# A hand-written list of steps laid in a new order, and the set-up operations of VectorE wait only for the producer they read

## The chip, the cores and the metric

The kernel runs on eight cores of one Trainium2 chip. Each core has one row of the batch and all weights; nothing is exchanged. The metric is the device time of the slowest core in microseconds, as the median of several executions.

## The reference, cut to what matters

One decoder layer over x of 8 x 2048 x 1024, depth 1, followed by a final norm. A core computes for its 2048 x 1024 rows:

```
h = rms_norm(x, g_mix);  z = h @ w_in + b_in      # 1024 -> 512 + 1024 + 1024 + 1024
u_a, u_b = z[:, :512], z[:, 512:1536]
gate_a, gate_b = sigmoid(z[:, 1536:2560]), sigmoid(z[:, 2560:])
y_a = s5(u_a)        # 32 groups, 64 complex states each: a scan, gelu, z * sigmoid(z @ w_glu + b)
y_b = rglru(u_b)     # causal conv of width 4; r, i = sigmoid(block-diagonal products);
                     # a = exp(-8 r softplus(-lam)); h_t = a h_(t-1) + sqrt(1 - a^2) i x_t
x = x + (gate_a * (y_a @ w_a_out) + gate_b * (y_b @ w_b_out)) @ w_o
h2 = rms_norm(x, g_ffn)
x = x + (silu(h2 @ w_gate) * (h2 @ w_up)) @ w_down        # hidden 2816
x = x + sigmoid(rms_norm(x, g_ple_gate) @ w_ple_gate + b) * rms_norm(p @ w_ple, g_ple)
out = rms_norm(x, g_final)
```

The S5 branch needs tables that depend on lam, dt, B and C alone (powers of exp(lam dt) up to 16, cosines and sines by which the complex scan is turned into two real ones, B and C scaled). The kernel computes them itself at its start.

## The kernel before, in words

The sequence is cut into four blocks of 512 tokens. Activations lie transposed (features on partitions, 512 tokens along the free axis), so a matmul is 128 x 128 by 128 x 512. The dense weights (63 slabs of 128 x 2048) come as f32 and are cast to bf16 by POOL's DMAs into nine slots (L757); SP stores a bf16 copy and fetches the slabs of the later blocks from it.

**One list for all engines.** `order()` builds a list of 978 steps, such as ("ub", 0, 3): kind, block, index. Every engine walks the whole list and issues its own part of each step, so the list gives the order of each in-order queue: TensorE, VectorE, ScalarE, POOL and SP. Between engines stand semaphores: one pair for each PSUM bank (`fill_of`, `drain_of`), and counters such as conv_v, lru_v, lru_a, a3_done, ud_p. Banks (`bank_table`) and weight slots (`slab_table`) are dealt out in the order of the list. The list has two hand-written parts: `OPENING`, block 0 up to its gates and the first transposes of block 1, and `BESIDE[b]`, which lays the steps of block b + 1 beside the dense products of block b. Its slots are M0 to M7 (merge), W0 to W3 (w_o), F2 to F21 (the 22 column pairs of the FFN), D0 to D13 (down product) and P0 to P3 (PLE gate).

**Kinds of steps, with the lines of the profile:**

- xl loads x (SP). xq squares a row tile (ScalarE L1146) and takes the root (POOL L762, L764). xs scales (VectorE L1428, waits for xq and for the gains). xt transposes (TensorE L865, evicted by ScalarE L1092).
- ua, ub, g0, h0, pa0, mg0 are products for the branches' inputs, the gates a and b and the merge (TensorE L858, evicted at L1092 or by VectorE). The eviction of ub i waits for the convolution before the last.
- lc is the convolution of one feature tile (VectorE L1438 to L1444). ri makes the gates r and i (TensorE L890, two tanh evictions at L1092). For an even tile the evictions wait for POOL's casts of the pair before, since they write the same buffers.
- lt multiplies (VectorE L1450) and waits for ri's second eviction. lg and lq (ScalarE L1177 to L1187) make exp, relu and square root for two tiles, with changes of the function table. le (VectorE L1458 products, L1462 scans, two of each) ends the recurrence of two tiles; in block 0 POOL casts the result (L817), from block 1 on VectorE does (L1470).
- sxm (TensorE L951) makes the states' inputs of half the groups in two banks, sxa (VectorE L1485 to L1489) turns and so drains them, sxb scans, sxc (L1509 to L1519) turns back, sxd writes the states (L1524 to L1527). sym (TensorE L965, L970) makes two outputs y; sya adds u's share, for which POOL makes a product first (L829, then VectorE L1532); syb is the gelu (ScalarE L1190). ut and zt transpose small tiles (L923, L935). zt 1 needs syb 2 and 3, and glm (TensorE L858, gated by gle on VectorE L1535) needs zt 1.
- k1, k2, k3, k4, k6 and lam make the tables (VectorE, helpers at L1264 to L1285, and ScalarE); k5 is TensorE's part. k1 begins with an Exp on ScalarE (L1101); k6's two halves make C's table (`s_out`) for sym.

**Helpers of the set-up.** Each operation of VectorE in k1 to k6 adds one to the semaphore set_v and begins with `chain()`, which waits until set_v has reached the number of all set-up operations issued so far.

## Time and profile before

| | |
|---|---|
| median of three executions | 1106.66 us (1103.04 to 1107.26) |
| profiled execution, its own time | 1102.95 us |
| its span, slowest core | 1101.4 us (the eight: 1096.7 to 1101.4) |
| mean clock granted to TensorE, by core | 0.964 to 0.967 of full speed |
| TensorE busy | 90% of the span |
| VectorE, ScalarE, POOL busy | 59%, 48%, 13% |

The span is the time between the first and the last instruction on the slowest core; the device time lies 1.5 us above it. A busy share is an average over the whole span. The clock granted is given in the table of windows as a share of 2.4 GHz (0.5 is 1.2 GHz). A timeline row gives the start, the busy time of a run of like instructions (from the start of the first to the end of the last), and in brackets the idle time of that engine before it with what ended it.

### The profile page before, as it was taken

The page shows a single profiled execution, that of the slowest core. Times are in us where ns is not written, and L with a number is a line of the kernel's source. Part 1 is how long each engine was busy: PE and PEld are TensorE (multiplying, and loading weights), DVE is VectorE, ACT ScalarE, POOL GpSimd, SP SyncE. Part 2 cuts the span into 40 slices and gives each one's busy share as a digit, 9 for nine tenths or more (in the row PEclk, how much of TensorE's full clock was granted, in tenths as well). Part 3 has the DMA queues.
Part 4 walks back from the last instruction along what each step waited for, and adds up shares of the span by engine and source line. Part 5 has one row for each costly group of instructions (what it writes and reads, how often), then busy time and mean ns, then how long its engine had stood idle before and what let it go on. Part 6 is the DMA issues. An engine that isn't in the chain of part 4 may idle for free.

```text
span 1101.4 us, 18751 instructions; the slowest of 8 cores (1096.7 to 1101.4 us)
## 1 busy us (share of the span) xinstructions
PE 991.8 (90%) x6016; PEld 483.9 (44%) x6016; DVE 653.2 (59%) x988; ACT 524.8 (48%) x754; POOL 145.4 (13%) x278
## 2 busy tenths in 40 slices
PE   1737959998998989999999999999999999999995
PEld 1224424553443444456444444464444444644442
DVE  4798876526785674856685556647865563411145
ACT  3465664336656463246676552256773432311124
POOL 5110322211111220020011110010000110100011
PEclk9866969999999999999999999999999999999998
DMA  9999899999997629759985649745444477455431
GB/s 203 217 186 169 131 135 241 250 194 226 192 178 230 200 101 285 224 121 235 230 236 154 201 133 276 262 118 189 137 132 146 152 228 249 134 193 154 115 106 77
DMA packets 75839, 202.07 MB, mean 183 GB/s; under 512 B 24416, under 2 KB 26592, under 8 KB 75744
## 3 DMA queue, kind: packets, MB, share of 16 engines
q1 hardware_dynamic: 63216, 159.21, 45.2%
q0 software_dynamic: 11952, 40.80, 25.0%
q8 instruction: 52, 0.85, 0.3%
q10 hardware_dynamic: 576, 0.85, 0.3%
q14 instruction: 43, 0.35, 0.1%
HBM read 203.62 MB, written 43.78 MB: 225 GB/s over the span
## 4 chain that ended last, share of the span: by engine, by line
PE 71%; DVE 10%; issue 8%; ACT 7%; DMA 2%; POOL 1%; DVEq 0%; SPq 0%; ACTq 0%; POOLq 0%
PE ps L858 40%; PE ps L1040 7%; PE ps L1050 5%; PE ps L1013 5%; PE ps L1078 4%; PE ps L1025 4%; PE ps L865 2%; DMA x_res<-x 2%; DVE lcx L1444 2%; PE ps L1062 1%; PE ps L970 1%; ACT hm L1092 1%; PE ps L965 1%; ACT L1092 1%; PE ps L890 1%
## 5 line engine op out<-in xcount | busy, mean ns | idle before, releaser
L858 PE MATMUL ps<-h,slot 128*128 128x512 bf16 x1216 | 269.0, 379 | 0.1
L858 PE MATMUL ps<-hm,slot 128*128 128x512 bf16 x896 | 224.6, 402 | 13.9 <-ACT hm L1092 4.6
L858 PEld LDWEIGHTS ps<-h,slot 128*128 128x128 bf16 x1216 | 118.4, 98 | 142.4 <-issue 1.7
L858 PEld LDWEIGHTS ps<-hm,slot 128*128 128x128 bf16 x896 | 90.1, 102 | 130.6 <-issue 38.6
L1580 DVE TENSOR_TENSOR hid<-ftmp,ps 128x512 bf16<-128x512 f32 x88 | 59.0, 683 | 131.3 <-ACT ftmp L1092 68.7
L1092 ACT ACTIVATE hid<-ps,hcol 128x512 f32<-128x512 f32 x58 | 39.7, 687 | 101.9 <-PE ps L858 101.8
L1040 PE MATMUL ps<-slot,hid 128*128 128x512 bf16 x384 | 87.5, 384 | 0.0
L1092 ACT ACTIVATE ftmp<-ps 128x512 f32<-128x512 f32 x88 | 51.2, 596 | 63.7 <-PE ps L858 55.7
L1444 DVE SCALAR_TENSOR_TENSOR lcx<-a2r,colp_sb,lcx 128x512 f32<-128x512 bf16 (+1 forms) x96 | 74.5, 776 | 10.3
L762 POOL TENSOR_SCALAR rcol<-stat 128x1 f32<-128x1 f32 x79 | 21.9, 277 | 382.1 <-ACT hid L1220 138.5
L1050 PE MATMUL ps<-slot,hid 128*128 128x512 bf16 x320 | 72.3, 379 | 0.0
L757 POOL DMA_DIRECT2D slot<-wall x64 | 35.6, 559 | 270.8 <-PE ps L858 200.4
L1092 ACT ACTIVATE hm<-ps,hcol 128x512 f32<-128x512 f32 x48 | 31.5, 685 | 75.5 <-PE ps L890 44.7
L1557 DVE SCALAR_TENSOR_TENSOR hid<-hid,ps 128x512 f32<-128x512 f32 x48 | 32.6, 684 | 57.0 <-PE ps L858 56.8
L1078 PE MATMUL ps<-slot,h 128*128 128x512 bf16 x256 | 60.5, 379 | 1.5 <-DVE ftmp L1606 1.1
L858 PE MATMUL ps<-A,slot 128*128 128x512 bf16 x256 | 59.5, 379 | 0.0
L1013 PE MATMUL ps<-slot,hid 128*128 128x512 bf16 x256 | 57.5, 379 | 0.9 <-DVE hid L1551 0.5
L1040 PEld LDWEIGHTS ps<-slot,hid 128*128 128x128 bf16 x384 | 37.6, 99 | 45.4 <-issue 2.3
L1220 ACT ACTIVATE hid<-x_res 128x1024 bf16<-128x1024 f32 x32 | 33.7, 1054 | 43.4 <-DVE x_res L1564 25.9
L1585 DVE TENSOR_TENSOR x_res<-x_res,ps 128x512 f32<-128x512 f32 x32 | 21.9, 685 | 48.2 <-PE ps L1050 48.2
L1576 DVE SCALAR_TENSOR_TENSOR xnf<-x_res,rcol,gB 128x1024 bf16<-128x1024 f32 x32 | 41.0, 1281 | 15.5 <-POOL rcol L764 15.5
L858 PE MATMUL ps<-w,slot 128*128 128x512 bf16 x192 | 47.0, 379 | 1.0 <-ACT w L1092 1.0
(204 smaller groups left out, 1371.8 us busy)
## 6 DMA issues: line engine op xcount, KB each, us to landing
slot<-w_bf SPq DMA_DIRECT2D x185, 512.0 KB, 5.1
slot<-wall POOLq DMA_DIRECT2D x63, 512.0 KB, 14.7
w_bf<-slot SPq DMA_DIRECT2D x52, 512.0 KB, 10.8
x_res<-x SPq DMA_DIRECT2D x16, 512.0 KB, 10.7
out<-x_res SPq DMA_DIRECT2D x15, 512.0 KB, 7.3
w_bf<-wall POOLq DMA_DIRECT2D x11, 512.0 KB, 20.2
stmp<-x SPq DMA_DIRECT2D x10, 512.0 KB, 6.0
gB<-gains SPq DMA_DIRECT2D x8, 512.0 KB, 10.1
```

Source lines behind the costliest of these rows:

```text
L757: e.dma_start(out=slots[slot_at[n]][:, 0:size], in_=src[:, 0:size]).then_inc(dcast[slot_at[n]], 16)
L858: mm = e.matmul(bank, lhsT=w[:, c0 + k * step:c0 + k * step + 128], rhs=rhs(k), start=(k == 0), stop=(k == kt - 1))
L1013: mm = e.matmul(bank[:, hf * 512:(hf + 1) * 512], lhsT=blk(hid, k)[:, i * 128:(i + 1) * 128], rhs=w[:, (k % 4) * 512:(k % 4 + 1) * 512], s ...
L1025: mm = e.matmul(bank[:, i * 256:(i + 1) * 256], lhsT=w[:, q * 1024 + k * 128:q * 1024 + (k + 1) * 128], rhs=blk(h2, k)[:, i * 256:(i + 1) ...
L1040: mm = e.matmul(bank, lhsT=blk(hid, k)[:, tt * 128:(tt + 1) * 128], rhs=w[:, (k % 4) * 512:(k % 4 + 1) * 512], start=(k == 0), stop=False)
L1050: mm = e.matmul(bank, lhsT=blk(hid, k)[:, j * 128:(j + 1) * 128], rhs=w[:, (k % 4) * 512:(k % 4 + 1) * 512], start=False, stop=(k == 21))
L1078: e.matmul(half, lhsT=blk(h2, k)[:, i * 128:(i + 1) * 128], rhs=w[:, (k % 4) * 512:(k % 4 + 1) * 512], start=(k == 0), stop=False)
L1092: e.activation(out=out, in_=in_, func=func, **kw).then_inc(drained_by(group), 1)
L1220: e.activation(out=gate_tmp(0).bitcast(BF16), in_=xr_tile(j), func=AF.Square, accum_out=stat[:, w:w + 1]).then_inc(nq_a, 1)
L1444: e.scalar_tensor_tensor(out=acc if k < 3 else xcb[i % 2], in0=ub[:, k:k + TB], scalar=col(C_CONVW + 8 * k + i), in1=acc, op0=ALU.mult, op ...
L1576: e.scalar_tensor_tensor(out=xnf[:, (j % 2) * D:(j % 2 + 1) * D], in0=xr_tile(j), scalar=rcol[:, w:w + 1], in1=gB[:], op0=ALU.mult, op1=AL ...
L1580: e.tensor_tensor(out=blk(hid, i), in0=F(i % 2), in1=bank_of(("fu", b, i)), op=ALU.mult).then_inc(drained_by(("fu", b, i)), 1)
```

## The change

Three things are changed. `OPENING` has the same steps in another order. `BESIDE` has the same steps of each block in other slots or another order inside a slot. And `chain`, `tt_` and `ts_` take a number `after`: the operation waits until set_v has reached that number (`after=0`: not at all), and they return the number of the operation issued. k1, k3, k4 and k6 use it. k3's small operations are also put in another order, and its intermediate results get buffers of their own (g 19, g 20, t1 to t4) where two shared one. No operation is added or dropped.

In k4 and in each half of k6 the second product of each of the two pairs is issued with `after=0` ("tt_(v4(p2), raw(Braw[:, 256:512]), power(pb), after=0)"). The diff of the rest, with OPENING and the slots M0 to F21 of the first block whole; the other slots change in the same manner:

```diff
@@ -42,64 +42,63 @@
 OPENING = (
-    ("init", 0, 0), ("k1", 0, 0), ("xq", 0, 0), ("xq", 0, 1), ("xs", 0, 0), ("xt", 0, 0), ("xs", 0, 1), ("xq", 0, 2), ("xq", 0, 3), ("k2", 0, 0), ("lam", 0, 0), ("xt", 0, 1), ("xs", 0, 2),
-    ("xs", 0, 3), ("k2", 0, 1), ("lc", 0, 0), ("xt", 0, 2), ("xt", 0, 3), ("ub", 0, 0), ("ub", 0, 1), ("lc", 0, 1), ("k2a", 0, 0), ("ub", 0, 2), ("k3", 0, 0), ("ua", 0, 0), ("ua", 0, 1), ("ua", 0, 2),
-    ("k4", 0, 0), ("ri", 0, 0), ("ua", 0, 3), ("ut", 0, 0), ("ri", 0, 1), ("lg", 0, 0), ("lt", 0, 0), ("ut", 0, 1), ("ub", 0, 3), ("lq", 0, 0), ("lt", 0, 1), ("lc", 0, 2), ("k5", 0, 0), ("le", 0, 0),
-    ("sxm", 0, 0), ("lc", 0, 3), ("ri", 0, 2), ("lt", 0, 2), ("ri", 0, 3), ("lt", 0, 3), ("ub", 0, 4), ("sxa", 0, 0), ("ub", 0, 5), ("lc", 0, 4), ("sxm", 0, 1), ("lc", 0, 5), ("lg", 0, 1),
-    ("k5", 0, 1), ("sxb", 0, 0), ("sxc", 0, 0), ("lq", 0, 1), ("g0", 0, 0), ("h0", 0, 0), ("sxd", 0, 0), ("g0", 0, 1), ("ub", 0, 6), ("sxa", 0, 1), ("sxb", 0, 1), ("ri", 0, 4), ("sxc", 0, 1),
-    ("h0", 0, 1), ("g0", 0, 2), ("ri", 0, 5), ("g0", 0, 3), ("le", 0, 1), ("k6", 0, 0), ("sxd", 0, 1), ("ub", 0, 7), ("lg", 0, 2), ("lt", 0, 4), ("lq", 0, 2), ("g0", 0, 4), ("lc", 0, 6), ("lt", 0, 5),
-    ("h0", 0, 2), ("h0", 0, 3), ("le", 0, 2), ("g0", 0, 5), ("ri", 0, 6), ("sym", 0, 0), ("lc", 0, 7), ("sya", 0, 0), ("h0", 0, 4), ("lt", 0, 6), ("syb", 0, 0), ("g0", 0, 6), ("syb", 0, 1),
-    ("ri", 0, 7), ("lg", 0, 3), ("sya", 0, 1), ("lq", 0, 3), ("h0", 0, 5), ("k6", 0, 1), ("lt", 0, 7), ("syb", 0, 2), ("zt", 0, 0), ("syb", 0, 3), ("sym", 0, 1), ("sya", 0, 2), ("sya", 0, 3),
-    ("g0", 0, 7), ("le", 0, 3), ("zt", 0, 1), ("glm", 0, 0), ("gle", 0, 0), ("xl", 1, 0), ("glm", 0, 1), ("xl", 1, 1), ("gle", 0, 1), ("gle", 0, 2), ("gle", 0, 3), ("h0", 0, 6), ("xl", 1, 2),
-    ("h0", 0, 7), ("xl", 1, 3), ("xq", 1, 0), ("pa0", 0, 0), ("pa0", 0, 1), ("xs", 1, 0), ("pa0", 0, 2), ("pa0", 0, 3), ("pa0", 0, 4), ("pa0", 0, 5), ("xq", 1, 1), ("xs", 1, 1), ("pa0", 0, 6),
-    ("xt", 1, 0), ("pa0", 0, 7), ("xt", 1, 1),
+    ("init", 0, 0), ("xq", 0, 0), ("xs", 0, 0), ("xt", 0, 0), ("k1", 0, 0), ("xq", 0, 1), ("xq", 0, 2), ("xq", 0, 3), ("xs", 0, 1), ("k2", 0, 0), ("xt", 0, 1), ("xs", 0, 2), ("lam", 0, 0),
+    ("xs", 0, 3), ("k2", 0, 1), ("lc", 0, 0), ("xt", 0, 2), ("xt", 0, 3), ("lc", 0, 1), ("ub", 0, 0), ("ub", 0, 1), ("k2a", 0, 0), ("ua", 0, 0), ("ua", 0, 1), ("ri", 0, 0), ("k3", 0, 0), ("ri", 0, 1),
+    ("ua", 0, 2), ("lt", 0, 0), ("ub", 0, 2), ("ua", 0, 3), ("ut", 0, 0), ("lt", 0, 1), ("lg", 0, 0), ("ub", 0, 3), ("k4", 0, 0), ("ut", 0, 1), ("lq", 0, 0), ("le", 0, 0), ("k5", 0, 0), ("ri", 0, 2),
+    ("lc", 0, 2), ("ri", 0, 3), ("lc", 0, 3), ("lt", 0, 2), ("lt", 0, 3), ("sxm", 0, 0), ("ub", 0, 4), ("ub", 0, 5), ("sxa", 0, 0), ("sxb", 0, 0), ("lg", 0, 1), ("lc", 0, 4), ("k5", 0, 1),
+    ("lq", 0, 1), ("sxm", 0, 1), ("sxc", 0, 0), ("g0", 0, 0), ("lc", 0, 5), ("sxd", 0, 0), ("ub", 0, 6), ("g0", 0, 1), ("h0", 0, 0), ("ri", 0, 4), ("g0", 0, 2), ("sxa", 0, 1), ("sxb", 0, 1),
+    ("ri", 0, 5), ("sxc", 0, 1), ("le", 0, 1), ("lt", 0, 4), ("g0", 0, 3), ("h0", 0, 1), ("ub", 0, 7), ("sxd", 0, 1), ("lt", 0, 5), ("lg", 0, 2), ("lq", 0, 2), ("g0", 0, 4), ("k6", 0, 0),
+    ("lc", 0, 6), ("le", 0, 2), ("sym", 0, 0), ("lc", 0, 7), ("h0", 0, 2), ("g0", 0, 5), ("h0", 0, 3), ("sya", 0, 0), ("ri", 0, 6), ("syb", 0, 0), ("h0", 0, 4), ("g0", 0, 6), ("lt", 0, 6),
+    ("sya", 0, 1), ("ri", 0, 7), ("lt", 0, 7), ("syb", 0, 1), ("lg", 0, 3), ("lq", 0, 3), ("k6", 0, 1), ("h0", 0, 5), ("syb", 0, 2), ("zt", 0, 0), ("sym", 0, 1), ("xl", 1, 0), ("syb", 0, 3),
+    ("g0", 0, 7), ("zt", 0, 1), ("sya", 0, 2), ("le", 0, 3), ("glm", 0, 0), ("sya", 0, 3), ("glm", 0, 1), ("gle", 0, 0), ("gle", 0, 1), ("gle", 0, 2), ("xl", 1, 1), ("xl", 1, 2), ("gle", 0, 3),
+    ("h0", 0, 6), ("h0", 0, 7), ("xq", 1, 0), ("pa0", 0, 0), ("pa0", 0, 1), ("xl", 1, 3), ("xs", 1, 0), ("pa0", 0, 2), ("pa0", 0, 3), ("pa0", 0, 4), ("xs", 1, 1), ("xq", 1, 1), ("pa0", 0, 5),
+    ("pa0", 0, 6), ("xt", 1, 0), ("pa0", 0, 7), ("xt", 1, 1),
 )
...
-        "M2": (("xq", 1, 2),), "M3": (("xq", 1, 3), ("xs", 1, 2),), "M5": (("xt", 1, 2), ("xs", 1, 3),), "M7": (("xt", 1, 3),), "W0": (("ua", 1, 0),), "W3": (("ua", 1, 1),),
-        "F2": (("ua", 1, 2), ("lc", 1, 0),), "F3": (("ua", 1, 3), ("ub", 1, 0),), "F4": (("ub", 1, 1), ("lt", 1, 0), ("ub", 1, 2), ("ut", 1, 0),), "F5": (("ri", 1, 0), ("lc", 1, 1), ("ut", 1, 1),),
-        "F7": (("ri", 1, 1), ("lc", 1, 2), ("lt", 1, 1),), "F8": (("lg", 1, 0),), "F9": (("ub", 1, 3), ("lq", 1, 0), ("lc", 1, 3), ("sxa", 1, 0),), "F10": (("sxm", 1, 0), ("le", 1, 0), ("ub", 1, 4),),
-        "F11": (("sxb", 1, 0), ("ri", 1, 2),), "F12": (("ri", 1, 3), ("lt", 1, 2), ("lt", 1, 3), ("lg", 1, 1), ("lc", 1, 4),), "F13": (("ub", 1, 5),),
-        "F14": (("sxc", 1, 0), ("sxd", 1, 0), ("lq", 1, 1),), "F15": (("ub", 1, 6),), "F16": (("le", 1, 1), ("sya", 1, 0), ("sya", 1, 1), ("sym", 1, 0), ("syb", 1, 0), ("syb", 1, 1), ("lc", 1, 5),),
-        "F17": (("sxa", 1, 1),), "F18": (("ri", 1, 4), ("sxm", 1, 1),), "F19": (("ri", 1, 5), ("lt", 1, 4), ("zt", 1, 0), ("ub", 1, 7), ("lc", 1, 6), ("sxb", 1, 1), ("lt", 1, 5),),
-        "F21": (("lg", 1, 2), ("lq", 1, 2), ("sxc", 1, 1), ("le", 1, 2),), "D0": (("lc", 1, 7), ("ri", 1, 6), ("sxd", 1, 1),),
+        "M0": (("xq", 1, 2),), "M1": (("xs", 1, 2),), "M2": (("xq", 1, 3),), "M5": (("xt", 1, 2), ("xs", 1, 3),), "M7": (("xt", 1, 3),), "W1": (("ua", 1, 0),), "W3": (("ua", 1, 1),),
+        "F2": (("ua", 1, 2), ("ua", 1, 3),), "F3": (("ub", 1, 0),), "F4": (("lc", 1, 0), ("ub", 1, 1), ("lt", 1, 0), ("ut", 1, 0),), "F5": (("ri", 1, 0), ("lc", 1, 1), ("ut", 1, 1),),
+        "F6": (("ub", 1, 2),), "F7": (("ri", 1, 1), ("lc", 1, 2), ("lt", 1, 1), ("ub", 1, 3), ("lc", 1, 3), ("sxa", 1, 0),), "F8": (("sxm", 1, 0),),
+        "F10": (("le", 1, 0), ("sxb", 1, 0), ("lg", 1, 0), ("lq", 1, 0), ("ub", 1, 4),), "F11": (("ri", 1, 2),), "F12": (("ri", 1, 3), ("lt", 1, 2), ("lt", 1, 3), ("lg", 1, 1), ("lc", 1, 4),),
+        "F13": (("ub", 1, 5), ("ub", 1, 6),), "F14": (("sxc", 1, 0), ("lq", 1, 1),), "F15": (("sxd", 1, 0),),
+        "F16": (("le", 1, 1), ("sya", 1, 0), ("sya", 1, 1), ("sym", 1, 0), ("syb", 1, 0), ("syb", 1, 1), ("lc", 1, 5),), "F17": (("sxa", 1, 1),), "F18": (("sxm", 1, 1), ("lt", 1, 4), ("ri", 1, 4),),
+        "F19": (("ri", 1, 5), ("zt", 1, 0), ("ub", 1, 7), ("lc", 1, 6), ("sxb", 1, 1), ("lt", 1, 5),), "F21": (("lg", 1, 2), ("lq", 1, 2), ("sxc", 1, 1), ("le", 1, 2),),
...
@@ -1261,11 +1260,13 @@
         def dve(e):
             done = 0
 
-            def chain():
+            def chain(after=None):
 
                 nonlocal done
-                if done:
-                    e.wait_ge(set_v, done)
+                if after is None:
+                    after = done
+                if after:
+                    e.wait_ge(set_v, after)
                 done += 1
 
             def zero(ap, value=0.0):
@@ -1273,16 +1274,18 @@
                 e.memset(ap, value).then_inc(set_v, 1)
                 done += 1
 
-            def tt_(out, a, c, op=ALU.mult):
-                chain()
+            def tt_(out, a, c, op=ALU.mult, after=None):
+                chain(after)
                 e.tensor_tensor(out=out, in0=a, in1=c, op=op).then_inc(set_v, 1)
-
-            def ts_(out, a, s1, s2=None, op0=ALU.mult, op1=None):
-                chain()
+                return done
+
+            def ts_(out, a, s1, s2=None, op0=ALU.mult, op1=None, after=None):
+                chain(after)
                 if op1 is None:
                     e.tensor_scalar(out=out, in0=a, scalar1=s1, scalar2=None, op0=op0).then_inc(set_v, 1)
                 else:
                     e.tensor_scalar(out=out, in0=a, scalar1=s1, scalar2=s2, op0=op0, op1=op1).then_inc(set_v, 1)
+                return done
 
             def reduce_angle(dst, src, whole, part):
                 ts_(whole, src, 1.0 / TWO_PI)
@@ -1318,7 +1321,7 @@
                     e.wait_ge(dpar, 16)
                     tt_(g(4), g(0), g(3))
                     mark("logm")
-                    tt_(g(5), g(1), g(3))
+                    tt_(g(5), g(1), g(3), after=0)
                     reduce_angle(g(6), g(5), g(7).bitcast(I32), g(8))
                     mark("theta")
                     ts_(g(5), g(6), 8.0)
@@ -1343,46 +1346,46 @@
                     mark("lam")
                 elif kind == "k3":
                     e.wait_ge(set_a, 9)
+                    mag3, pr3, pi3 = (a.rearrange("q (i d) -> q i d", d=16) for a in (mag, Pr, Pi))
+                    q3 = lambda a: a.rearrange("q (i p) -> q i p", p=16)
                     ts_(v3(cosT[:]), scr3[:, :, 16:80], -1.0, 1.0, ALU.mult, ALU.add)
-                    ts_(pcs.rearrange("q (i d) -> q i d", d=16), scr3[:, :, 0:16], -1.0, 1.0, ALU.mult, ALU.add)
-                    ts_(g(13).unsqueeze(2), scr3[:, :, 80:81], -1.0, 1.0, ALU.mult, ALU.add)
+                    cos_p = ts_(pcs.rearrange("q (i d) -> q i d", d=16), scr3[:, :, 0:16], -1.0, 1.0, ALU.mult, ALU.add, after=0)
+                    cos_k = ts_(g(13).unsqueeze(2), scr3[:, :, 80:81], -1.0, 1.0, ALU.mult, ALU.add, after=0)
                     mark("cos")
-                    mag3, pr3, pi3 = (a.rearrange("q (i d) -> q i d", d=16) for a in (mag, Pr, Pi))
-                    tt_(Pr, mag, pcs)
-                    tt_(Pi, mag, psn)
-                    tt_(kk_t[:, 0:16].unsqueeze(2), mag3[:, :, 7:8], g(13).unsqueeze(2))
-                    mark("pow")
-                    tt_(kk_t[:, 16:32].unsqueeze(2), mag3[:, :, 7:8], g(12).unsqueeze(2))
-                    tt_(g(11), g(1), g(1))
-                    tt_(g(10), g(10), g(11), ALU.add)
-                    chain()
+                    im = tt_(Pi, mag, psn, after=0)
+                    re = tt_(Pr, mag, pcs, after=cos_p)
+                    tt_(kk_t[:, 16:32].unsqueeze(2), mag3[:, :, 7:8], g(12).unsqueeze(2), after=0)
+                    tt_(kk_t[:, 0:16].unsqueeze(2), mag3[:, :, 7:8], g(13).unsqueeze(2), after=cos_k)
+                    sq = tt_(g(11), g(1), g(1), after=0)
+                    less = ts_(g(14).unsqueeze(2), pr3[:, :, 0:1], -1.0, None, ALU.add, after=re)
+                    norm = tt_(g(10), g(10), g(11), ALU.add, after=sq)
+                    tt_(g(16).unsqueeze(2), pi3[:, :, 0:1], g(1).unsqueeze(2), after=im)
+                    tt_(g(19).unsqueeze(2), pi3[:, :, 0:1], g(0).unsqueeze(2), after=0)
+                    fr_a = tt_(g(15), g(14), g(0), after=less)
+                    fi_a = tt_(g(20), g(14), g(1), after=0)
+                    chain(norm)
                     e.reciprocal(out=g(10), in_=g(10)).then_inc(set_v, 1)
-                    ts_(g(14).unsqueeze(2), pr3[:, :, 0:1], -1.0, None, ALU.add)
-                    tt_(g(15), g(14), g(0))
-                    tt_(g(16).unsqueeze(2), pi3[:, :, 0:1], g(1).unsqueeze(2))
-                    tt_(g(15), g(15), g(16), ALU.add)
-                    tt_(g(17), g(15), g(10))
-                    tt_(g(15).unsqueeze(2), pi3[:, :, 0:1], g(0).unsqueeze(2))
-                    tt_(g(16), g(14), g(1))
-                    tt_(g(15), g(15), g(16), ALU.subtract)
-                    tt_(g(18), g(15), g(10))
-                    p1, p2 = stmp[:, 0:256], stmp[:, 256:512]
+                    fr_b = tt_(g(15), g(15), g(16), ALU.add, after=fr_a)
+                    fi_b = tt_(g(19), g(19), g(20), ALU.subtract, after=fi_a)
+                    tt_(g(17), g(15), g(10), after=fr_b)
+                    tt_(g(18), g(19), g(10), after=fi_b)
+                    t1, t2, t3, t4 = (stmp[:, 256 * q:256 * q + 256] for q in range(4))
                     e.wait_ge(dset, 16 * 3)
-                    q3 = lambda a: a.rearrange("q (i p) -> q i p", p=16)
                     fr, fi = (g(c).unsqueeze(2).broadcast_to([128, 16, 16]) for c in (17, 18))
-                    tt_(q3(p1), q3(Craw[:, 0:256]), fr)
-                    tt_(q3(p2), q3(Craw[:, 256:512]), fi)
-                    tt_(Cre, p1, p2, ALU.subtract)
-                    tt_(q3(p1), q3(Craw[:, 0:256]), fi)
-                    tt_(q3(p2), q3(Craw[:, 256:512]), fr)
-                    tt_(Cim, p1, p2, ALU.add)
+                    tt_(q3(t1), q3(Craw[:, 0:256]), fr)
+                    re = tt_(q3(t2), q3(Craw[:, 256:512]), fi, after=0)
+                    tt_(q3(t3), q3(Craw[:, 0:256]), fi, after=0)
+                    im = tt_(q3(t4), q3(Craw[:, 256:512]), fr, after=0)
+                    tt_(Cre, t1, t2, ALU.subtract, after=re)
+                    tt_(Cim, t3, t4, ALU.add, after=im)
                     e.wait_ge(set_p, SET_P["CB"])
                     cb3 = CB.rearrange("q (a i c) -> q a i c", a=2, c=32)
+                    both = done
                     for r0, c0 in ((0, 0), (64, 16)):
                         rs = slice(r0, r0 + 64)
-                        chain()
+                        chain(both)
                         e.tensor_copy(out=cb3[rs, 0, :, c0:c0 + 16], in_=q3(Cre)[rs]).then_inc(set_v, 1)
-                        ts_(cb3[rs, 1, :, c0:c0 + 16], q3(Cim)[rs], -1.0)
+                        ts_(cb3[rs, 1, :, c0:c0 + 16], q3(Cim)[rs], -1.0, after=0)
                     mark("cprime")
                 elif kind == "k4":
                     p1, p2 = stmp[:, 0:2048], h2_f[:, 0:2048]
...
```

## Rows read from the trace of the kernel before

**Rows 1.** The page: the span, and each engine's busy time, share and instructions

```profile
span 1101.4 us, 18751 instructions; the slowest of 8 cores (1096.7 to 1101.4 us)
...
PE 991.8 (90%) x6016; PEld 483.9 (44%) x6016; DVE 653.2 (59%) x988; ACT 524.8 (48%) x754; POOL 145.4 (13%) x278
```

**Rows 2.** Table of windows: us, busy (instructions) by engine, PEclk, DMA, GB/s

```profile
42.00:154.00 112.00, 71.39 (x680) 35.34 (x680) 99.27 (x159) 67.95 (x99) 22.05 (x31) 0.76 0.94 162
154.00:182.00 28.00, 24.35 (x226) 11.80 (x227) 16.12 (x22) 12.92 (x20) 5.75 (x9) 0.81 0.98 200
182.00:1088.00 906.00, 881.99 (x5048) 429.92 (x5046) 510.35 (x753) 423.69 (x606) 98.40 (x201) 1.00 0.67 186
```

**Rows 3.** Timeline of VectorE, block 0: start, us, line, op, out<-in, count [idle before]

```profile
8.47 0.46 DVE L1278 TENSOR_TENSOR s_near<-s_near 128x16 f32<-128x16 f32 x2
...
14.45 2.48 DVE L1428 SCALAR_TENSOR_TENSOR lcx<-x_res,rcol,gA 128x1024 bf16<-128x1024 f32 x2 [2.99 <-DMA gA<-gains]
...
23.90 2.48 DVE L1428 SCALAR_TENSOR_TENSOR lcx<-x_res,rcol,gA 128x1024 bf16<-128x1024 f32 x2
...
42.18 0.69 DVE L1285 TENSOR_SCALAR cosT<-h 128x1024 f32<-128x1024 f32 x1 [1.61 <-ACT h L1117]
...
47.04 0.46 DVE L1278 TENSOR_TENSOR s_near<-s_near 128x16 f32<-128x16 f32 x2
...
53.47 2.29 DVE L1278 TENSOR_TENSOR stmp<-hid,ftmp 128x2048 f32<-128x2048 f32 x1
...
98.28 0.40 DVE L1509 TENSOR_TENSOR crt<-stmp,kk_t 128x8 f32<-128x8 f32 x4
```

**Rows 4.** Timeline of VectorE, end of block 0's scan

```profile
137.27 4.83 DVE L1444 SCALAR_TENSOR_TENSOR lcx<-a2r,colp_sb,lcx 128x512 f32<-128x512 bf16 x3
...
160.53 1.29 DVE L1532 TENSOR_TENSOR stmp<-stmp,ps 128x512 f32<-128x512 f32 x2 [6.14 <-PE ps L970]
...
164.13 1.25 DVE L1462 TENSOR_TENSOR_SCAN ftmp<-hm,carry_lru,ftmp 128x512 f32<-128x512 f32 x1
```

**Rows 5.** Timeline of ScalarE, block 0

```profile
16.99 1.02 ACT L1092 ACTIVATE hm<-ps 128x1024 bf16<-128x1024 bf16 x1 [3.08 <-PE ps L865]
...
118.18 1.27 ACT L1092 ACTIVATE hm<-ps,hcol 128x512 f32<-128x512 f32 x2 [4.82 <-POOL A L817]
...
162.80 0.63 ACT L1190 ACTIVATE w<-stmp 128x512 bf16<-128x512 f32 x1
```

**Rows 6.** Timeline of ScalarE, gates of block 1 beside FFN 0

```profile
325.46 1.28 ACT L1177 ACT_TABLE_LOAD   x1
...
334.69 0.60 ACT L1092 ACTIVATE ftmp<-ps 128x512 f32<-128x512 f32 x1
```

**Rows 7.** Waits of VectorE, 42 to 154 us: total, times, longest

```profile
DVE ftmp L1450 <- ACT ftmp L1092: 1.7, 1, 1.7
...
DVE hm L1458 <- ACT hm L1187: 1.6, 1, 1.6
DVE a2r L1438 <- ACT a2r L1092: 0.8, 1, 0.8
```

**Rows 8.** Timeline of POOL, casts of the scan's result

```profile
116.37 1.60 POOL L817 CAST A<-ftmp 128x512 bf16<-128x512 f32 x1
...
165.73 0.61 POOL L817 CAST A<-ftmp 128x512 bf16<-128x512 f32 x1
```

**Rows 9.** Timeline of TensorE, end of block 0's opening

```profile
160.36 3.59 PE L858 MATMUL ps<-hm,slot 128*128 128x512 bf16 x8
...
166.48 3.84 PE L858 MATMUL ps<-w,slot 128*128 128x512 bf16 x16 [0.96 <-ACT w L1092]
...
181.89 0.61 PE L865 MATMUL ps<-ident_bf,lcx 128*128 128x128 bf16 x8 [0.76 <-DVE lcx L1428]
```

**Rows 10.** Timeline of TensorE, block 1's scan beside FFN 0

```profile
274.47 3.27 PE L858 MATMUL ps<-hm,slot 128*128 128x512 bf16 x8 [3.06 <-DVE stmp L1489]
...
314.24 0.70 PE L951 MATMUL ps<-w,s_in 128*64 128x64 bf16 x32 [1.29 <-ACT hm L1092]
```

More of the change, by code:

```diff
@@ L58 @@
     {
[9 rows of a table removed]
-        "D6": (("glm", 1, 0), ("gle", 1, 0),), "D7": (("glm", 1, 1), ("xl", 2, 2), ("gle", 1, 1),),
[3 rows of a table removed]
-    },
-    {
[13 rows of a table removed]
[13 rows of a table added]
+    },
+    {
[12 rows of a table added]
     },
     {
[1 row of a table removed]
[1 row of a table added]
         "M5": (("lc", 3, 0), ("sxd", 3, 0),), "M7": (("sya", 3, 0), ("sya", 3, 1), ("sym", 3, 0), ("ub", 3, 2), ("lc", 3, 1), ("syb", 3, 0), ("bo", 3, 0), ("syb", 3, 1), ("ri", 3, 0),),
[7 rows of a table removed]
[7 rows of a table added]
         "D10": (("pa", 2, 3),),
@@ L100 @@
     {
-        "M0": (("po", 2, 1), ("po", 2, 2),), "M1": (("po", 2, 3),), "D0": (("pe", 3, 0),), "D3": (("pq", 3, 0), ("pa", 3, 0), ("pe", 3, 1), ("pa", 3, 1), ("pq", 3, 1),), "D6": (("pe", 3, 2),),
-        "D7": (("pq", 3, 2), ("pq", 3, 3),), "D8": (("pe", 3, 3),), "D9": (("pa", 3, 2),), "D10": (("pa", 3, 3),),
+        "M0": (("po", 2, 1), ("po", 2, 2),), "M2": (("po", 2, 3),), "D0": (("pq", 3, 0), ("pa", 3, 0),), "D1": (("pa", 3, 1), ("pe", 3, 0),), "D3": (("pe", 3, 1),),
+        "D4": (("pq", 3, 1), ("pe", 3, 2),), "D7": (("pq", 3, 2), ("pq", 3, 3),), "D8": (("pe", 3, 3), ("pa", 3, 2),), "D9": (("pa", 3, 3),),
     },
@@ L1395, in dve @@
                         tt_(v4(p1), raw(Braw[:, 0:256]), power(pa))
-                        tt_(v4(p2), raw(Braw[:, 256:512]), power(pb))
+                        tt_(v4(p2), raw(Braw[:, 256:512]), power(pb), after=0)
                         tt_(dst, v4(p1), v4(p2), op)
@@ L1416, in dve @@
                         tt_(v5(p3), rows(Cre), powers(ca))
-                        tt_(v5(p4), rows(Cim), powers(cb))
+                        tt_(v5(p4), rows(Cim), powers(cb), after=0)
                         chain()
```

52 rows, old and new, of the table BESIDE are left out of this document.

## The prediction

> **What bounds the kernel now.** I read the page first: TensorE is busy for 991.8 of the span's 1101.4 us, VectorE for 653.2 [rows 1]. That is an average over stages, so the table of windows comes next. From 182 us to 1088 us TensorE is busy 882.0 of 906.0 us at full clock; from 42 to 154 us it has work for only 71.4 of 112.0 us while VectorE is busy for 99.3, and the clock granted to TensorE is 0.76 [rows 2]. So a faster VectorE can pay in block 0 alone, up to the end of its scan. Behind that, time moves only where the dense stream on TensorE is made to stop or a stop is taken away. The span went by 1102.95 us of the profiled execution, 3.7 us under the median of 1106.66. I sum against 1102.95 and add the 3.7 at the end. A difference under 0.5% (5.5 us) is what a measurement of this kernel can't tell from none; the chances use that bound (1101.1 and 1112.2 us).
>
> **The change, part by part.**
>
> (a) *Waits taken away.* The chain's dependent 16-column operations start 0.28 us apart (47.04: two of them last 0.46), while the four independent 8-column ones at 98.28 are done in 0.40, (0.40 - 0.17) / 3 = 0.08 apart [rows 3]. A removed wait on the predecessor is worth 0.20. In k3, which now runs from 42.18 to the first wide product at 53.47 [rows 3], 11.3 us, some 23 of the waits either go or are on a producer two or more operations back: -4.7. k4 and the first half of k6 lose two each: -0.8. Sum -5.5, all on VectorE's path to the end of the last convolution (the three L1444 steps that begin at 137.27 [rows 4]). Bounds 0 and -6.
>
> (b) *k1 moves behind xt 0.* Its Exp on ScalarE now stands behind the eviction of the first transpose, which ends at 18.0 [rows 5]. VectorE's k1 steps, some eleven by 0.28 from 8.47 on, lay ahead of the first normalisation, which the gains hold until 14.45 [rows 3]: free. They come to lie between xs 0 and xs 1, about 18.3 to 21.1. Then xs 3 ends at 27.2 instead of 23.90 + 2.48 = 26.38 [rows 3], and everything behind it is 0.9 later. Bounds -0.5 (k3's larger slack takes it up) and +2.2 (one more table load, 1.28 [rows 6], if the Exp finds another table in place).
>
> (c) *Idle time of VectorE laid anew.* Between k3's start and the end of the scan it waits for ScalarE three times: 1.7 ahead of lt 3, 1.6 ahead of le 2, 0.8 ahead of lc 4, 4.1 in all [rows 7]. In the new order lt 4 stands directly behind le 1. It needs the evictions of ri 4, and these need POOL's two casts of le 1, which can start only as the scans end: 1.60 for a cast (116.37) [rows 8], then two tanh evictions in 1.27 (118.18) [rows 5]. Before, k6 and sxd 1 covered this; now 2.4 us show. With 0.8 and 1.8 ahead of le 0 and lt 3 the new sum is 5.0: +1.0 (-1 to +3).
>
> (d) *h0 4 on ScalarE* lies between syb 0 and lg 3: one eviction of 0.6 more on the way to the last gates: +0.6 (0 to +0.7).
>
> (e) *sya 3 behind le 3.* sym 1 ends at T = 160.42, as g0 7 starts behind it at 160.36 [rows 9]. Now sya 2 and sya 3 start at once (160.53, 1.29 for both) and le 3 follows [rows 4]; syb 3 ends at 162.80 + 0.63, T + 3.0 [rows 5]; zt 1 follows and glm starts at 166.48, T + 6.06 [rows 9]. In the new order VectorE does sya 2, then le 3 (two products and two scans, 161.8 to 165.4, the second scan at 164.13 for 1.25 [rows 4]), then sya 3. POOL is worse: the product that sya 3 needs (some 1.1) stands behind le 3's two casts (the second 0.61 at 165.73 [rows 8], the first about 1.5) and the issue of a slot's cast (0.6): le 3's first scan ends at about T + 3.3, and the product is ready at about T + 7.1. sya 3 ends at T + 7.8, syb 3 at 8.4, zt 1 with its evictions (2.7) at T + 11.1: glm +5.0 (+3 to +6). No other work of TensorE is queued ahead of zt 1: its queue is in order.
>
> (f) *xs 1 of block 1* lies earlier; the stop of 0.76 ahead of its transpose (181.89) goes [rows 9]: -0.7 (0 to -0.8).
>
> (g) *The clock.* The stretch 154 to 182 was granted 0.81, the mean of a part at half clock (eight matmuls from 160.36 in 3.59) and a part at full clock (sixteen from 166.48 in 3.84) [rows 2, 9]. It fell in the stretch in which TensorE had least to do, and came back once it ran without a stop. A new idle of 5 us ahead of zt 1 can put glm's sixteen at 1.2 GHz: +3.5 if all, 0 if none; I take half, +1.7.
>
> Opening: -5.5 + 0.9 + 1.0 + 0.6 + 5.0 - 0.7 + 1.7 = +3.0.
>
> (h) *Block 1's scan beside FFN 0.* Away goes the stop ahead of ub 4 of block 1, which stood directly behind sxm 0 and waited for sxa 0 (3.06 at 274.47), and the slow matmuls after it at a lower clock (eight in 3.27, where 3.84 / 2 = 1.9 is the time at full clock [rows 9]): -3.06 - 1.4 = -4.4 [rows 10]. Against that, slot F10 puts le 0, sxb 0, lg 0 and lq 0 together. lg and lq with their two table changes hold ScalarE from 325.46 until its next silu ends at 335.29, 9.8 us [rows 6]; VectorE's le in front of the product of hid takes about 4.5 (3.6 as in (e), and two small copies and two casts that it has from block 1 on). ScalarE's silu 10 and VectorE's hid 10 wait for that, and the three pairs of banks of the FFN fill: TensorE may run three column pairs ahead, 3 x 3.5 = 10.4 us (sixteen matmuls each, 3.84 at 166.48 less the drain of the last [rows 9]), and stops at ffm 13 for about 2.9 (9.8 + 4.5 - 10.4 = 3.9, of which 1 overlaps; bounds 0 and 7). ri 4 stands directly behind sxm 1, in the banks that sxa 1 must drain, by four products of some 0.6; the old sequence cost 1.29 at 314.24 [rows 10], the new one 2.7 (it is like that of 274.47, with less ahead of VectorE): +1.4. ub 3 between ri and sxa: +1.0. Sum -4.4 + 2.9 + 1.4 + 1.0 = +0.9 (-3 to +5).
>
> (i) *Blocks 1 to 3.* Steps change places inside a stream that holds TensorE over 97% busy [rows 2]: 0 (-2 to +2). DMAs: SP's queue is passed by xl 0 of block 1, which is now issued ahead of glm and its slab's store and holds the queue until k6's second half has left its buffer; the transposes that need x come 20 us later. No wait of TensorE's behind 42 us ends with a DMA in the view of waits, so 0 (0 to +1.3, the size of the short waits there [rows 10]). No instruction's work on TensorE is added or removed.
>
> Sum: +3.0 + 0.9 = +3.9 against 1102.95, so 1106.85, and on the median **1110.6 us**.
>
> At (a) a rule stands against the row. The rows show 0.28 and 0.08. The Trainium skill, "VectorE: DVE Perf Modes", section "The DRAIN you can't avoid", says that eight copies took the same time with a semaphore after each and with one after the last, "the semaphore costs nothing extra here". By that rule (a) is 0 and the sum +9.4; by the rows it is -5.5. The trace so far disagrees with it.
>
> **The rivals.**
>
> A, *faster*. The gain of VectorE is carried through, and the stops of (c), (g) and (h) don't come. Then lc 7's three steps, which take 4.83 at 137.27 [rows 4], 1.6 each where a like one over 512 elements takes some 0.8, while POOL's product for sya 0 runs, no longer meet it: -2.4. With (b) and (d) at about 1.5, and (e) at +5.0: -5.5 + 1.5 + 5.0 - 0.7 - 2.4 - 4.4 = -6.5, so 1100.2. For it: VectorE's stretch is plainly the bound [rows 2]. Against it: (c) and (e) follow from in-order queues.
>
> B, *slower*, one mechanism: F10. VectorE meets le 0 ahead of hid 10 and must wait for the square root that ends ScalarE's chain; if hid 10 ends later than TensorE reaches ffm 13 by more than the 2.9 taken, the loss is the rest: 9.8 + 4.5 less the 10.4 of lead is 3.9, and a lead of only two pairs (6.9) makes it 7.4, that is +4.5 over the forecast: 1115.1. It decides where lg starts, after or before silu 9. For it: the same group of gates and the silu behind it took ScalarE 9.8 us once already [rows 6]. Against: silu 9 may be through before lg starts.
>
> C, *waits are free*: the 0.28 belongs to the operation and not to its wait, and (a) gives nothing: +5.5, so 1116.1. Against: 0.28 and 0.08 are plain.
>
> D, *the order says less than it seems*: VectorE's steps end where they did, what is gained is waited for at the same evictions, TensorE's stream from 182 us on is what it was: 1106.7.
>
> **How the numbers follow.** Forecast 0.40, A 0.22, B 0.20, C 0.08, D 0.10. The forecast's own range is 1106 to 1114. The range runs from A's 1101 (a little inside its lower end) to B and C, 1117.5; out of it I leave 2 in 10. Faster by over 0.5%: 0.17 of A and 0.03 of D, 0.20. Slower: 0.10 of the forecast, 0.17 of B, 0.07 of C and 0.02 of D, 0.36. The rest is 0.44.
>
> **What the profile after would show.** (a) k3 from its first to its last small operation in 6 to 7 us; if 11, C. (b) k1's operations on VectorE between the first two L1428. (c) an idle of about 2.4 ahead of lt 4 that ScalarE ends, with POOL's cast as its releaser. The last convolution ends at 138 to 139 instead of 142.1. (e) TensorE idle for about 5 us ahead of the second zt, with glm 11 us behind sym 1; if it is 6, step (e) is wrong and I am near A. (g) glm's matmuls at 0.24 or 0.43 us each. (h) a stop of TensorE at ffm 13 near 290 to 300 us, released by VectorE's hid; over 7 us is B, none is A. The prediction is wrong if TensorE's idle time behind 182 us changes by more than 5 us, or if a DMA ends a wait there.

## The result, and the profile after

After: 1107.38 us, median of 22 executions (1105.53 to 1198.42). Before: 1105.38, median of 22. The ratio is 1.0022, 95% interval 1.0015 to 1.0029: the change makes the kernel slower, by 2.4 us by the ratio and 2.0 between the medians. (In some executions pairs of cores are granted a mean clock of 0.94 and take some 15 us more; the ratios of e2, e4, e5 and e13, and of e11 with one, take such ones in.) The profiled execution after took 1106.96 us. The first line of its page, and the table of windows (us, busy time and instructions of each engine, clock granted to TensorE, DMA share, GB/s), beside [rows 1, 2]:

```profile
span 1105.4 us, 18731 instructions; the slowest of 8 cores (1099.8 to 1105.4 us)
```

```profile
42.00:154.00 112.00, 70.04 (x726) 36.67 (x726) 95.37 (x159) 70.49 (x100) 19.82 (x28) 0.78 0.99 167
154.00:182.00 28.00, 21.02 (x163) 9.82 (x162) 12.52 (x16) 10.20 (x17) 6.62 (x10) 0.74 0.85 187
182.00:1088.00 906.00, 881.75 (x5049) 429.63 (x5048) 510.94 (x755) 420.07 (x601) 102.93 (x200) 0.99 0.66 186
```

VectorE does in 95.4 us what took 99.3 between 42 and 154, but from 154 to 182 TensorE has 3.3 us less done than before, at a lower clock (0.74 for 0.81). Behind 182 us its idle time is as before (24.3 of the 906 us, before 24.0), and no wait of it there is ended by a DMA. Where the time goes is seen by noting when TensorE starts a given step. The table has the start of the step's first matmul, as a mean over the six cores of the profiled execution whose matmul records are complete, and for each kernel the difference from before (e1 and so on are the experiments below; the last row is the end of the last matmul):

| step | before | after | e10 | e1 | e3 | e6 | e9 |
|---|---|---|---|---|---|---|---|
| xt 3, block 0 | 26.1 | +1.1 | +1.5 | +0.2 | +0.2 | 0.0 | -0.3 |
| k5 0 | 67.4 | -2.9 | +2.8 | -4.8 | 0.0 | -4.9 | -5.0 |
| ri 7 (behind the last lc) | 139.6 | -2.9 | +3.2 | -4.6 | -0.6 | -5.3 | -5.1 |
| sym 1 | 154.1 | -2.6 | +3.7 | -4.6 | -0.6 | -5.3 | -5.1 |
| glm 0 | 163.7 | +3.0 | +9.4 | -4.6 | -0.5 | -5.4 | -5.0 |
| merge of block 0 | 179.5 | +4.2 | +10.7 | -4.6 | -0.5 | -5.4 | -5.0 |
| wo 0 | 194.3 | +4.4 | +11.2 | -3.8 | -0.1 | -0.9 | -4.7 |
| ffm 10 | 264.5 | +5.6 | +12.4 | -2.8 | +1.2 | +1.2 | -3.1 |
| ffm 18 | 305.9 | +3.1 | +9.9 | -3.0 | -1.3 | -1.2 | -8.0 |
| down product 0 | 326.8 | +6.4 | +12.2 | -3.0 | +1.9 | +2.3 | -5.8 |
| merge of block 1 | 416.1 | +6.1 | +12.1 | -3.1 | +2.0 | +2.2 | -6.1 |
| merge of block 2 | 654.4 | +3.6 | +9.6 | -2.7 | -0.5 | -0.3 | -8.5 |
| end | 1085.2 | +3.6 | +9.6 | -2.7 | -0.5 | -0.3 | -8.5 |

Two cautions. The eight cores of this profile of before average 1098.6 us, those of 12 to 24 other executions of it 1100.2, so all differences here are up to 1.5 us too high. For after it is some 0.8: its own profile averages 1102.2, its 20 undisturbed executions 1102.9. And where slots were filled anew, a step between two rows may have changed places: ffm 10 and ffm 18 compare only with kernels that have the same slots. The lines of after below are of core 6, those of an experiment of its slowest core if no core is named.

**The waits.** Timeline of VectorE after, k3 (start, us, line, operation, tiles, count, and in brackets the idle time before), and the places ahead of lt 3, lt 4, in lc 7, ahead of lt 7:

```profile
43.07 0.69 DVE L1287 TENSOR_SCALAR cosT<-h 128x1024 f32<-128x1024 f32 x1 [1.32 <-ACT h L1116]
...
45.70 0.50 DVE L1279 TENSOR_TENSOR s_near<-s_near 128x16 f32<-128x16 f32 x4
...
49.56 0.69 DVE L1453 SCALAR_TENSOR_TENSOR hm<-hm,lcx 128x512 f32<-128x512 f32 x1
...
79.63 0.69 DVE L1453 SCALAR_TENSOR_TENSOR ftmp<-ftmp,lcx 128x512 f32<-128x512 f32 x1 [1.66 <-ACT ftmp L1091]
...
113.59 0.69 DVE L1453 SCALAR_TENSOR_TENSOR hm<-hm,lcx 128x512 f32<-128x512 f32 x1 [2.29 <-ACT hm L1091]
...
133.22 4.56 DVE L1447 SCALAR_TENSOR_TENSOR lcx<-a2r,colp_sb,lcx 128x512 f32<-128x512 bf16 x3
...
141.52 1.65 DVE L1453 SCALAR_TENSOR_TENSOR ftmp<-ftmp,lcx 128x512 f32<-128x512 f32 x1 [1.94 <-ACT ftmp L1091]
```

k3 runs from 43.07 to 49.56, 6.5 us, where it took 11.3 [rows 3]. Four 16-column operations with an older producer last 0.50, two dependent ones had lasted 0.46. The waits ahead of lt 3 and lt 4 are 1.66 and 2.29, and one of 1.94 stands ahead of lt 7.

**The end of the opening.** POOL, VectorE and TensorE after, to be read with [rows 4, 8, 9]:

```profile
161.29 0.61 POOL L816 CAST A<-ftmp 128x512 bf16<-128x512 f32 x1
161.85 0.60 POOL L756 DMA_DIRECT2D slot<-wall  x1
162.47 1.06 POOL L828 TENSOR_TENSOR stmp<-w,dtab 128x512 f32<-128x512 bf16 x1
```

```profile
163.70 0.69 DVE L1535 TENSOR_TENSOR stmp<-stmp,ps 128x512 f32<-128x512 f32 x1 [2.50 <-POOL stmp L828]
```

```profile
165.36 1.91 PE L934 MATMUL ps<-w,bpg_sb 128*32 128x128 bf16 x64 [6.01 <-ACT w L1189]
168.24 5.53 PE L857 MATMUL ps<-w,slot 128*128 128x512 bf16 x16 [0.96 <-ACT w L1091]
...
278.18 3.62 PE L857 MATMUL ps<-h,slot 128*128 128x512 bf16 x16
...
286.86 0.38 PE L889 MATMUL ps<-lcx,wr_sb 128*128 128x512 bf16 x1 [0.75 <-ACT hm L1091]
...
290.30 1.89 PE L857 MATMUL ps<-h,slot 128*128 128x512 bf16 x8 [0.74 <-DVE hid L1583]
...
319.02 0.58 PE L889 MATMUL ps<-lcx,wr_sb 128*128 128x512 bf16 x1 [2.85 <-DVE stmp L1491]
...
320.00 4.75 PE L857 MATMUL ps<-h,slot 128*128 128x512 bf16 x16
```

The cast of le 3, the issue of a slot and then the product stand in a row on POOL, sya 3 waits for them, and TensorE idles 6.01 us ahead of zt 1. The first glm follows at a lower clock (sixteen in 5.53, before 3.84). Beside FFN 0 TensorE stops at ri 3, in ffm 13 and at ri 4 of block 1; the sixteen matmuls behind the last stop take 4.75 instead of 3.62.

**What the new slots win.** From the merge of block 1 to that of block 2 the new slots win 2.4 us. TensorE of before has these stops there, and after has none of them:

```profile
550.71 0.38 PE L890 MATMUL ps<-lcx,wr_sb 128*128 128x512 bf16 x1 [0.49 <-DVE lcx L1444]
...
575.09 0.38 PE L890 MATMUL ps<-lcx,wr_sb 128*128 128x512 bf16 x1 [0.71 <-DVE lcx L1444]
...
630.62 0.61 PE L865 MATMUL ps<-ident_bf,xnf 128*128 128x128 bf16 x8 [0.67 <-ACT hm L1092]
```

### The profile page after: what moved, and what is told of

Its sections match the earlier page's. It is cut to its first block, busy times and chain, and to the rows that moved or that the text cites. A ratio compares the mean times of both kernels' runs of the same rounds, so it can differ in the third digit from the quotient of the medians.

```text
span 1105.4 us, 18731 instructions; the slowest of 8 cores (1099.8 to 1105.4 us)
## 1 busy us (share of the span) xinstructions
PE 990.4 (90%) x6016; PEld 484.4 (44%) x6016; DVE 652.1 (59%) x988; ACT 522.7 (47%) x753; POOL 153.1 (14%) x278
## 4 chain that ended last, share of the span: by engine, by line
PE 72%; issue 9%; ACT 7%; DVE 7%; DMA 2%; POOL 1%; DVEq 0%; ACTq 0%; SPq 0%; POOLq 0%
PE ps L857 40%; PE ps L1039 7%; PE ps L1049 5%; PE ps L1012 5%; PE ps L1077 5%; PE ps L1024 4%; PE ps L864 2%; DMA x_res<-x 1%; PE ps L1061 1%; PE ps L889 1%; DMA w_bf<-slot 1%; ACT hm L1091 1%; DVE lcx L1447 1%; ACT L1186 1%; PE ps L969 1%
## 5 line engine op out<-in xcount | busy, mean ns | idle before, releaser
L857 PE MATMUL ps<-hm,slot 128*128 128x512 bf16 x896 | 217.0, 392 | 5.2 <-ACT hm L1091 5.0
L763 POOL TENSOR_TENSOR rcol<-rcol,cst 128x1 f32<-128x1 f32 x79 | 50.8, 643 | 12.1 <-POOL rcol L761 0.6
```

Source lines behind the costliest of these rows:

```text
L763: e.tensor_tensor(out=rcol[:, c:c + 1], in0=rcol[:, c:c + 1], in1=half_col, op=ALU.pow).then_inc(root_p, 1)
L857: mm = e.matmul(bank, lhsT=w[:, c0 + k * step:c0 + k * step + 128], rhs=rhs(k), start=(k == 0), stop=(k == kt - 1))
```

## The experiments

Each is built from the kernel before or after. "Change" means a difference from the base named. Ratios are against the kernel before, run on the same chip.

**e1, the waits alone.** Base before:

```diff
-  e.wait_ge(set_v, done)
+  e.wait_ge(set_v, after)      # and k1, k3, k4, k6 as in after; OPENING, BESIDE unchanged
```

> The lists of before, only the set-up operations wait for their producer alone. Theory (a) of the prediction, the waits cost 0.20 us each on VectorE's path: k3 in 6 to 7 us instead of 11.3, the last convolution 5 us earlier, the whole kernel 4 to 6 us faster (ratio about 0.995 to 0.996). Rival C, waits are free: k3 still 11 us, ratio 1.000. Second rival, VectorE gets the time back and spends it waiting for ScalarE or for TensorE at the next evictions: k3 shorter, but ratio 0.998 to 1.000.

Measured 1101.41 us, ratio 0.9971 (0.9957 to 0.9986): 3.2 us faster. k3 takes 6.6 us (41.40 to 47.97), and 4.6 us are kept up to the merge (table). Then 0.9 goes by wo 0 and 1.0 more by ffm 10. So the first theory is right at VectorE, the whole kernel gains less than it said, and the second rival holds in part.

**e2, the new opening with the waits, BESIDE of before.**

> New opening and new waits, the slots beside the dense products as before. By the milestones of the profiles after and before, the opening alone ends about 4 us later on TensorE and the stops at sxm 0 and ri 4 of block 1 stay as they were: theory (opening is what costs) ratio 1.003 to 1.005 against before. Rival (the slots beside FFN 0 are what costs): 1.000 to 1.001.

Ratio 1.0083 (1.0046 to 1.0120). The six executions in which all cores kept their clock have a median of 1108.5, 1.0032, that is +3.5 us. The opening costs, as expected.

**e3, the new BESIDE alone.**

> Opening and set-up as before, only the slots beside the dense products are new. Theory: beside FFN 0 the new slots lose 2 us and win about 3 us back from the PLE gate of block 0 to the merge of block 2, ratio 0.999 to 1.000. Rival (what I forecast for h and i, +0.9 and 0): 1.001.

1104.47 us, 0.9985 (0.9976 to 0.9995): 1.6 us faster, more than the theory said and against the rival, which is my forecast. With e2 (+3.5) it makes 1.9 of the change's 2.4 us, so the new opening and the new slots, each on its own, nearly add up to the whole. From the start of FFN 0 to the down product the new slots lose 2.3 us, and win 2.3 back from there to the merge of block 2 (table).

**e4, sya 3 ahead of le 3.** Base after:

```diff
-  ("sya", 0, 2), ("le", 0, 3), ("glm", 0, 0), ("sya", 0, 3), ("glm", 0, 1),
+  ("sya", 0, 2), ("sya", 0, 3), ("le", 0, 3), ("glm", 0, 0), ("glm", 0, 1),
```

> The kernel after with one step moved: sya 3 of block 0 stands ahead of le 3 again. Theory (e): zt 1 starts 3 us behind the end of sym 1 again instead of 12, glm follows, 5 us are won, and the clock's 1.4 us too: ratio 0.995 to 0.997 against before, that is 5 to 6 us faster than after. Rival (the gain is spent at the next wait, le 3 now late for the merge): at most 2 us faster than after.

glm 0 starts 5.6 us earlier than in after (at 161.1, 2.5 ahead of before) and at full clock. But the merge starts 1.3 us later than in after, and the kernel is no faster: 1.0101 (1.0050 to 1.0153), 1109.9 in the two executions that kept their clock. TensorE and ScalarE of e4:

```profile
186.85 1.01 PE L864 MATMUL ps<-ident_bf,lcx 128*128 128x128 bf16 x8 [10.24 <-DVE lcx L1431]
```

```profile
182.99 1.06 ACT L1145 ACTIVATE lcx<-gD 128x1024 bf16<-128x1024 f32 x1 [12.27 <-DMA gD<-x]
```

The square of row tile 1 waits 12.27 us for its load, which was issued at 154.0 behind two stores and a load of gains and landed 28.8 us later; in before it was issued right behind the first, and took 15.7 to 18.6. My theory of (e) was right for glm and missed the limit behind it; the rival's outcome came, by another cause than le 3. In after the load is nearly as late (22 to 27 us), and the stop of (e) hides it.

**e5, e4 with xl 1 behind xl 0.**

```diff
-  ("sym", 0, 1), ("xl", 1, 0), ("syb", 0, 3),  ...  ("gle", 0, 2), ("xl", 1, 1), ("xl", 1, 2),
+  ("sym", 0, 1), ("xl", 1, 0), ("xl", 1, 1), ("syb", 0, 3),  ...  ("gle", 0, 2), ("xl", 1, 2),
```

> The kernel after with sya 3 of block 0 ahead of le 3 (as in the run before) and xl 1 of block 1 directly behind xl 0, as in the kernel before. Theory: with sya 3 early glm starts 5.7 us earlier than in after, and what gave it back was the load of block 1's row tile 1, which lies behind two stores and a load of gains on SP and lands 22 to 29 us after its issue; issued beside xl 0 it lands in 17, the stop of 10 us ahead of xt 1 goes, the merge of block 0 starts 6 to 7 us earlier than in after, ratio 0.996 to 0.998 against before. Rival, traffic of the weight casts makes the load late wherever it is issued: the stop stays over 5 us and the ratio over 1.001.

The load lands 15 to 19 us after its issue, and the stop ahead of xt 1 falls from 10.2 to 1.1 us. The merge starts 3.3 us earlier than in after on the cores that kept their clock, half of what was expected: POOL makes the root of tile 0 late, as it waits 10.90 us for a store in front of it. These cores end 2.1 us earlier than after's. The whole kernel was slower, 1.0118 (1.0101 to 1.0135): in each execution at least two cores had a mean clock under 0.95. In the profiled one four were granted 0.81 for over 100 us, so what the two moves are worth to the whole kernel is not shown. The windows from 160 to 280 us of core 0 and of core 4:

```profile
160.00:280.00 120.00, 114.89 (x637) 55.61 (x637) 54.39 (x78) 38.13 (x58) 18.35 (x38) 0.81 1.00 222
```

```profile
160.00:280.00 120.00, 112.19 (x718) 56.56 (x715) 62.50 (x93) 49.28 (x73) 20.67 (x41) 1.00 1.01 230
```

**e6, old opening, waits, new BESIDE.**

> The old opening with the new waits and the new slots beside the dense products. If the parts add up: 0.9971 x 0.9985 = 0.9956. Rival, the 4.6 us that the waits give by the end of the opening are lost in the slots (a slab that lands late): 0.998.

1102.42 us, 0.9975 (0.9965 to 0.9984). It doesn't add up: 4.5 us of the 5.4 go between the merge and wo 0. POOL, VectorE and TensorE there (core 4):

```profile
180.81 0.61 POOL L756 DMA_DIRECT2D slot<-wall  x1 [10.76 <-DMA w_bf<-slot]
```

```profile
182.50 1.29 DVE L1431 SCALAR_TENSOR_TENSOR lcx<-stmp,rcol,gA 128x1024 bf16<-128x1024 f32 x1 [4.34 <-POOL rcol L763]
```

```profile
191.09 0.61 PE L864 MATMUL ps<-ident_bf,lcx 128*128 128x128 bf16 x8 [2.94 <-DVE lcx L1431]
```

POOL can refill a slot only when its store has been read out; it waits 10.76 us for that, the root of row tile 2 is queued behind, and VectorE and TensorE wait in turn.

**e7, e6 with ri 4 ahead of sxm 1.**

```diff
-  "F18": (("sxm", 1, 1), ("lt", 1, 4), ("ri", 1, 4),), "F19": (("ri", 1, 5), ("zt", 1, 0), ...
+  "F18": (("ri", 1, 4), ("sxm", 1, 1),), "F19": (("ri", 1, 5), ("lt", 1, 4), ("zt", 1, 0), ...
```

> The run above with ri 4 of block 1 ahead of sxm 1 again (slots F18 and F19 as before). Theory (h), second part: the stop of 2.85 us ahead of ri 4 and the half-clock matmuls behind it go, FFN 0 ends 2 to 3 us earlier, ratio 0.002 to 0.003 lower than the run above. Rival: the stop moves to sxm 1, as in the kernel before (1.3 us), and 1 us or less is won.

0.9963 (0.9950 to 0.9977), 1.3 us less than e6. From the start of FFN 0 to the down product TensorE takes 2.5 us less than in e6: the theory. The intervals of e6 and e7 overlap, and so do those of e7 and e8 below, so these two steps rest on the traces.

**e8, e7 with the gates spread.**

```diff
-  "F8": (("sxm", 1, 0),), "F10": (("le", 1, 0), ("sxb", 1, 0), ("lg", 1, 0), ("lq", 1, 0), ("ub", 1, 4),), "F11": (("ri", 1, 2),)
+  "F8": (("sxm", 1, 0), ("lg", 1, 0),), "F9": (("lq", 1, 0),), "F10": (("le", 1, 0), ("ub", 1, 4),), "F11": (("sxb", 1, 0), ("ri", 1, 2),)
```

> The run above with lg 0, lq 0 and sxb 0 of block 1 spread over slots F8 to F11 as in the kernel before. Theory (h), first part: the group in F10 makes ScalarE and VectorE late and TensorE stops 1.7 us and runs at half clock around ri 3 and ffm 13; apart, those stops go and 1.5 to 3 us are won. Rival B of the prediction (F10 decides, 4 us and more): over 4 us won. Second rival: the gates come no later than they are needed and nothing is won.

0.9951 (0.9938 to 0.9964). From ffm 10 to ffm 14 TensorE is 2.6 us quicker than in e7, but a stop of 2.8 stands ahead of sxm 1 (1.3 in before), and from the start of FFN 0 to the down product 0.4 is left. Rival B, which wanted over 4 us, is refuted: F10 costs 2.6 us where it stands, and when it is undone most of that is lost again at the next stop.

**e9, e8 with slots M0 to W3 of before.**

```diff
-  "M0": (("xq", 1, 2),), "M1": (("xs", 1, 2),), "M2": (("xq", 1, 3),), ... "W1": (("ua", 1, 0),),
+  "M2": (("xq", 1, 2),), "M3": (("xq", 1, 3), ("xs", 1, 2),), ... "W0": (("ua", 1, 0),),
```

> The run before (old opening, new waits, gates spread, ri 4 ahead) with slots M0 to W3 of block 0 as in the kernel before. Theory, the new M slots ask for row tiles 2 and 3 of block 1 before POOL's queue, which waits for stores, can give their roots: the stop of 2.94 us ahead of xt 3 goes, FFN 0 begins 3 us earlier, ratio about 0.992 to 0.993 against before. Rival, the stores pace this stretch in any order: 1 us or less is won, 0.995.

1097.06 us, 0.9924 (0.9909 to 0.9940). 4.7 of the 5.0 us are kept to wo 0: the theory.

**e10, after with the old set-up code.**

> The kernel after with the old set-up code, in which every operation waits for the last: the new lists alone. Theory (a): the whole opening of after ends 4.6 us later on VectorE. If all of it is carried, ratio 1.006 against before; if part of it is taken up by waits on loads, as in the run with the waits alone (4.6 at the end of the opening, 2.7 at the end), 1.004 to 1.005. Rival C, waits are free: 1.002, as after.

1.0076 (1.0059 to 1.0092). At the end it is 6.0 us behind after in the table: in the new order the waits' gain is carried whole. Rival C is refuted twice, by e1 and by this.

**e11, after with k1 in front; e12, after with k6's first half ahead of lt 4; e13, after with lt 7 behind k6's second half.**

```diff
-  ("xt", 0, 0), ("k1", 0, 0), ("xq", 0, 1),           # e11: k1 directly behind init
-  ("le", 0, 1), ("lt", 0, 4),                         # e12
+  ("le", 0, 1), ("k6", 0, 0), ("lt", 0, 4),
-  ("ri", 0, 7), ("lt", 0, 7), ("syb", 0, 1),          # e13: lt 7 directly behind ("k6", 0, 1)
```

> The kernel after with k1 at the front again, ahead of the first squares. Theory (b): the row tiles are normalised 0.9 to 1.2 us earlier, and the opening ends that much earlier. Rival: the time is taken up ahead of k3, since VectorE waits there for ScalarE anyway, and nothing is won by the first ua.

> The kernel after with the first half of k6 between le 1 and lt 4, as in the kernel before. Theory (c): it covers the wait of VectorE ahead of lt 4 (2.4 us in the forecast), the last convolution ends about 2 us earlier. Rival: the wait is met again further on (at le 2, which then waits for ScalarE longer) and under 0.5 us is won.

> The kernel after with lt 7 of block 0 behind the second half of k6 again. The order of the opening costs 3.9 us by the first zt, where the forecast had 2.5 and its term (b) proved to be nothing. Theory: what the forecast missed is the wait of 1.9 us of VectorE ahead of lt 7, which waits for the gates of ri 7 and holds up k6's second half and with it sym 1, which waits 1.6 us for that table: sym 1 starts 1.5 to 1.9 us earlier. Rival: sym 1 also waits for the evictions of ScalarE in front of zt 0, and under 0.5 us is won.

e11: 1.0028 (1.0007 to 1.0048), the end within 0.1 us of after. Its first transpose was 0.7 us later in that profile, so from there 0.6 is won: too little to tell. e12: 1.0026 (1.0016 to 1.0036), no faster than after; in its profile it ends 1.5 us later, of which 0.6 is there at xt 3. One of its waits of VectorE from 28 to 156 us (total, times, longest) shows why nothing is won:

```profile
DVE hm L1461 <- ACT hm L1186: 3.1, 1, 3.1
```

The wait of 2.29 ahead of lt 4 is gone, and le 2 waits 3.1 for the square root where it waited 0.8: the rival. e13: 1.0036 (1.0001 to 1.0071); the wait of 1.94 ahead of lt 7 is gone, and sym 1 starts no earlier. Its rival holds too: the second half of zt 0, ahead of sym 1, waits for an eviction of ScalarE that comes behind the gates of ri 7, 9.18 us in e13 and as long in after:

```profile
152.00 1.05 PE L934 MATMUL ps<-w,bpg_sb 128*32 128x128 bf16 x32 [9.19 <-ACT h L1091]
```


**e14, e9 with glm 0 at the head of D6.**

```diff
-  "D6": (("xq", 2, 1), ("pe", 0, 1), ("pq", 0, 1), ("glm", 1, 0), ("gle", 1, 0),),
+  "D6": (("glm", 1, 0), ("gle", 1, 0), ("xq", 2, 1), ("pe", 0, 1), ("pq", 0, 1),),
```

> The fastest run so far with glm 0 and gle 0 of block 1 at the head of slot D6, ahead of xq 1, pe 1 and pq 1. Theory: the stop of 1.92 us ahead of the second glm is the wait for two evictions that ScalarE makes behind xq and pe; it goes, ratio 0.0015 lower. Rival: ScalarE is held by xq 0, which waits for the scan in front of both, and nothing is won.

1095.99 us, 0.9900 (0.9863 to 0.9938). From the down product's second half to the PLE gate it gains 1.6 us on e9, as expected; the two intervals overlap, so against e9 it is not shown. Its median is the lowest of all.

## Why the prediction was right or wrong

The direction of the sum was right, and its size was not. The forecast of 1110.6 is 3.2 us high. 1.3 of that is the base: three executions of before had a median of 1106.66, 22 have 1105.38. The other 1.9 is the change, +3.9 in the sum and +2.0 between the medians. That the sum gave 1106.85 for a profiled execution and the one after took 1106.96 is luck: the profiled one of before lay 2.4 below the median of 22, that of after 0.4.

The step that failed is the price of the new slots, (h) and (i), +0.9 in the sum. With the new slots alone (e3) the kernel is 1.6 us faster. Term (i) was put at 0, with bounds -2 to +2, since the stream was over 97% busy; it is -2.7, outside its own bounds. Term (h) is 2.3 for 0.9. The opening, +3.0 in the sum, is +4.0 at the start of FFN 0 in the profile and +3.5 in e2. My highest chance, 0.44, stood on a change within 0.5%, called untellable. That was wrong too: the interval of 22 executions is 0.14% wide and lies above 1. The terms:

- (a) -5.5. Measured -4.6 in the old order (e1) and -6.1 at ri 7 in the new (e10 against after). k3's part, 4.7 forecast, is 4.8. The Trainium skill's sentence ("VectorE: DVE Perf Modes", "The DRAIN you can't avoid"), that the semaphore costs nothing extra, would have given 0; the traces disagree, with 6.5 us for k3 instead of 11.3.
- (b) +0.9. Between 0.1 and 0.6 (e11). (c) +1.0: two waits came where forecast, 2.29 for 2.4 and 1.66 for 1.8. (d) +0.6: 0.3 from ri 7 to sym 1. But e10 shows that the new order costs 3.2 by ri 7 where b and c made 1.9. As means over the cores of the table, k3 starts 1.6 us later in e10 than before (42.2 for 40.6), and VectorE's waits of over 0.6 us from there to the end of lc 7 are 2.0 longer (4.8 for 2.8). So (c) was half its size: I had taken 4.1 us of waits from the slowest core of before, which had the most of all eight. Why k3 starts later is open: in e11 k1 is in front again, and k3 starts at 41.7 as in after. Term (a) and these errors cancel: -2.6 at sym 1 for my -3.0.
- (e) +5.0: 5.6 (glm 0 in after against e4). The chain of POOL, VectorE, ScalarE was right link by link. What lay behind it, the load of row tile 1, I passed over with "come 20 us later": the step on DMAs was wrong. In after the stop of (e) covers the load, so that it adds nothing; but (e) alone isn't what the merge waits for, since e4 takes that stop away and wins nothing, and on the undisturbed cores of e5, with both gone, the merge starts 3.3 us sooner.
- (f) -0.7: -0.6. (g) +1.7: 1.4 at the second glm and 0.3 behind it.
- (h) +0.9: 2.3 (+4.0 at the start of FFN 0, +6.4 at the down product). The stop at ub 4 went: 4.8 us from ffm 10 to ffm 11, 0.7 of it sxm 0, which stands ahead of ffm 10 now, so 4.1 for 4.4. F10 cost 2.6 for 2.9, but not as one stop in ffm 13: that one, released by hid as forecast, is 0.74, and ri 3 has others. ri 4 cost 2.5 for 1.4, as I left out the lower clock behind its stop (1.1 us). For ub 3 and the slots up to ffm 10 0.9 is left, for 1.0.
- (i) 0, bounds -2 to +2: -2.7. Short waits of the old slots beside the dense products of block 1 went, 1.4 us in its FFN and 1.1 from its down product to its PLE gate (shown above); 0.3 comes ahead of its merge. I had read them as noise in a full stream.

So errors of both signs met in the sum of the profiles: the opening 1.0 too low, (h) 1.4 too low and (i) 2.7 too high. Of rival A the -2.4 never came: lc 7 takes 4.56, before 4.83.

## What to carry to other kernels

Waits between neighbours of one in-order engine are worth removing where that engine is the bound: 0.2 us each here, 3.2 us in all (e1), where the new slots alone gave 1.6 (e3) and the new opening cost. When an order is changed, look per queue at what the moved step now stands behind, DMA issues and refills among them, and test the parts alone: the new opening on top of the waits took 7 us (e2 against e1). A term read from the slowest core of one profile is one of eight: take its mean over the cores. A stop that is removed shows the next limit only when it is gone, so price what is late next before counting the gain.

## What the hardware showed that I had not expected

- A store and a refill share a slot: POOL waited 10.76 us for the store and held a 0.2 us operation for that time.
- The same 512 KB load took 15.7 to 18.6 us issued right behind the load ahead of it (before), and 21.9 to 28.8 with two stores and a load of gains issued between the two (after, e4).
- In e5 always, and in about half of the executions of e2, e4 and e13, pairs of cores ran at a mean clock of about 0.94 or less. In the profile of e5, TensorE of core 0 was granted 0.81 for over 100 us with a busy share of 96%, while core 4 had 1.00 at 93%. That is neither of the two levels, 1.2 and 2.4 GHz. All four kernels have the new opening, but after has it too, and only 1 of its 22 executions was slowed in this way. The cause stays open.
